# A mixed head of key, value and first query tile, constants in one array, and token rows for the norm on ScalarE's DMA queue

### What does this kernel compute?

```
h = rms_norm(x, norm_g)                      # x: 4096 tokens x 1024, mean of squares over the 1024
q, k, v, z_a, u_b, z_b, g_a, g_b = split(h @ w_in)
attn = windowed_gqa(q, k, v, sink) * silu(z_a)          # 8 heads of 64, 2 key heads, |t-s| <= 128
pool = multiscale_pool(u_b, pool_w, pool_scale) * silu(z_b)
merged = sigmoid(g_a) * (attn @ w_branch_a) + sigmoid(g_b) * (pool @ w_branch_b)
out = rms_norm(x + merged @ w_out, final_norm_g)        # all in float32
```

### What does the change do?

The diff puts the first query tile into the head, in steps between those of keys and values, and loads the early weights in ten pieces (keys and values in quarters, queries in halves). The warm-up is 512, 512, 512 and 128 columns instead of 512, 512, 128 and 128. The squares are no longer taken from the transposed chunks: ScalarE issues six loads of 128x1024 token rows (512 KB each) between its high parts of chunks 6 and 7, and squares each with a sum along the row, which gives the mean of squares directly. The adds on GpSimd and VectorE and the small matmuls go. The transposes of 1/rms stand inside the third query tile. The edge mask, the sink, the pool scale and the counts come in one 128x78 load, the final gain in a later one.

```diff
-EARLY = 2
-CONSTANTS_AT = INDEX[("q", 3)]
-HALF = D // 2
+EARLY = 3
+EARLY_PIECES = (("k", 0), ("v", 0), ("q", 0), ("k", 1), ("v", 1), ("k", 2), ("v", 2), ("q", 1), ("k", 3), ("v", 3))
+EARLY_TILE = {"k": 0, "v": 1, "q": 2}
+EARLY_CHUNKS = {"k": 2, "v": 2, "q": 4}
+CONSTANTS_AT = INDEX[("za", 0)]
+FINAL_GAIN_AT = INDEX[("u", 1)]
...
-        square = [u_flat[:, 0:HT], u_flat[:, HT:2 * HT],
-                  sums[:, :, :].rearrange("p a b -> p (a b)")[:, 0:HT], rstd_row[:, :]]
-        ssq = scratch[:, :, :].rearrange("p a b -> p (a b)")[:, 0:HT]
+        rows = [u_flat[:, 0:D], u_flat[:, D:2 * D], sums[:, :, :].rearrange("p a b -> p (a b)")[:, 0:D]] +               [arena_f[:, m * D:(m + 1) * D] for m in range(3)]
...
         def split_count(w):
-            return EARLY + w + 1
+            return len(EARLY_PIECES) + max(w - EARLY + 1, 0)
         def raw_count(w):
-            return 16 * (w // RAWS + 1 - (w % RAWS < EARLY))
-        def early(w, half):
-            cols = slice(half * HALF, (half + 1) * HALF)
+            return 16 * (w // RAWS)
...
             def load_constants():
-                sp.dma_start(edges[:, :], edge_mask.to_broadcast([P, 2])).then_inc(const_in, 16)
-                sp.dma_start(sink[:, :], attn_sink.to_broadcast([P, NH])).then_inc(const_in, 16)
-                with nc.allow_non_contiguous_dma("512 values, once"):
-                    sp.dma_start(half_scale[:, :], pool_scale.rearrange("g p -> p g"))\
-                      .then_inc(const_in, 16)
-                sp.dma_start(recip[:, :, :, :].rearrange("p g s e -> p (g s e)"),
-                             edge_counts.to_broadcast([P, NG * 2 * EDGE])).then_inc(const_in, 16)
-                sp.dma_start(g_final[:, :], final_g.to_broadcast([P, D])).then_inc(const_in, 16)
-            for half in range(2):
-                for w in range(EARLY):
-                    load_early(w, half)
-                    load_input(EARLY * half + w)
-            for k in range(2 * EARLY, KD):
-                load_input(k)
-            load_weight(2)
+                sp.dma_start(const[:, :], consts).then_inc(const_in, 16)
+            def load_final_gain():
+                sp.dma_start(g_final[:, :], final_g.to_broadcast([P, D])).then_inc(final_in, 16)
+            load_early(("k", 0))
+            load_input(0)
+            load_early(("v", 0))
+            load_input(1)
+            load_early(("q", 0))
+            load_early(("k", 1))
+            load_early(("v", 1))
+            load_input(2)
+            load_input(3)
+            load_early(("k", 2))
+            load_early(("v", 2))
+            load_input(4)
+            load_early(("q", 1))
+            load_input(5)
+            load_early(("k", 3))
+            load_early(("v", 3))
+            load_input(6)
+            load_input(7)
             for w in range(RAWS, NW):
                 if w == CONSTANTS_AT:
                     load_constants()
+                if w == FINAL_GAIN_AT:
+                    load_final_gain()
...
-            pool.wait_ge(warmed, 1)
-            for k in range(1, KD // 2):
-                pool.wait_ge(squared, k + 1)
-                if k > 1:
-                    pool.wait_ge(summed_first, k - 1)
-                nc.gpsimd.tensor_tensor(ssq, square[0] if k == 1 else ssq, square[k],
-                                        ALU.add).then_inc(summed_first, 1)
...
-            def input_square(k):
-                if k >= KD // 2:
-                    act.wait_ge(summed_first, max(k - KD // 2, 1))
-                nc.scalar.activation(square[k % (KD // 2)], xt[:, k, :], ACT.Square).then_inc(squared, 1)
+            def load_rows(m):
+                if m == 3:
+                    act.wait_ge(h_lo_done, 4)
+                act.dma_start(rows[m], x_rows[m * P:(m + 1) * P, :]).then_inc(rows_in[m], 16)
+            def row_square(m):
+                act.wait_ge(rows_in[m], 16)
+                nc.scalar.activation(rows[m], rows[m], ACT.Square, scale=D ** -0.5,
+                                     accum_out=x_mean[:, m:m + 1]).then_inc(squared, 1)
             act.dma_start(g_col[:, :], norm_g_t).then_inc(gain_in, 16)
             act.wait_ge(made, 1)
-            nc.scalar.activation(ones_r[:, :], ones[:, :], ACT.Copy).then_inc(ones_done, 1)
+            nc.scalar.activation(x_ms[:, :], minus_half[:, :], ACT.Copy).then_inc(table_in, 1)
             act.wait_ge(gain_in, 16)
             input_hi(0)
             act.wait_ge(split_hi, 1)
-            split_early(1, 0)
+            split_early(("v", 0))
             input_hi(1)
-            split_early(0, 1)
+            split_early(("q", 0))
+            split_early(("k", 1))
+            split_early(("v", 1))
             input_hi(2)
-            split_early(1, 1)
-            for k in range(3, KD):
-                input_hi(k)
-                input_square(k - 3)
-            split(2)
-            for k in range(KD - 3, KD):
-                input_square(k)
+            input_hi(3)
+            split_early(("k", 2))
+            split_early(("v", 2))
+            input_hi(4)
+            split_early(("q", 1))
+            input_hi(5)
+            split_early(("k", 3))
+            split_early(("v", 3))
+            input_hi(6)
+            for m in range(NT):
+                load_rows(m)
+            input_hi(7)
             act.wait_ge(made, 5)
             nc.scalar.activation(dist, dist, ACT.Abs).then_inc(dist_abs, 1)
-            def sum_hi():
-                act.wait_ge(summed, KD // 2)
-                nc.scalar.activation(ss_hi, ssq, ACT.Copy).then_inc(ss_hi_done, 1)
             def keep_rstd():
                 act.wait_ge(rstd_turned, 1)
                 for t in tiles:
                     split(INDEX[t] + AHEAD)
+            row_square(0)
+            row_square(1)
             split(INDEX[("k", 0)] + AHEAD)
-            sum_hi()
+            for m in range(2, NT):
+                row_square(m)
             split(INDEX[("v", 0)] + AHEAD)
...
-            for k in range(3, KD):
-                input_lo(k)
-            split(2)
-            for k in range(KD // 2 + 1, KD):
-                dve.wait_ge(squared, k + 1)
-                if k > KD // 2 + 1:
-                    dve.wait_ge(summed, k - KD // 2 - 1)
-                nc.vector.tensor_tensor(square[0], square[0], square[k - KD // 2], ALU.add).then_inc(summed, 1)
-            dve.wait_ge(summed, KD // 2 - 1)
-            dve.wait_ge(summed_first, KD // 2 - 1)
-            nc.vector.tensor_tensor(ssq, ssq, square[0], ALU.add).then_inc(summed, 1)
-            def sum_lo():
-                dve.wait_ge(ss_hi_done, 1)
-                nc.vector.tensor_tensor(ss_lo, ssq, ss_hi.bitcast(F32), ALU.subtract)\
-                  .then_inc(ss_lo_done, 1)
+            input_lo(3)
+            split_early(("k", 2))
+            split_early(("v", 2))
+            input_lo(4)
+            split_early(("q", 1))
+            input_lo(5)
+            split_early(("k", 3))
+            split_early(("v", 3))
+            input_lo(6)
+            input_lo(7)
             split(INDEX[("k", 0)] + AHEAD)
-            sum_lo()
             def constants():
                 dve.wait_ge(const_in, 16 * N_CONST)
                 dve.wait_ge(const_done, 3)
             def mean_squares():
-                dve.wait_ge(ss_reduced, 1)
-                nc.vector.tensor_scalar(x_ms[:, :], ssq_bank[:, 0:8 * NT:8], 1.0 / D, EPS, ALU.mult,
+                dve.wait_ge(table_in, 1)
+                dve.wait_ge(squared, NT)
+                nc.vector.tensor_scalar(x_ms[:, :], x_mean[:, :], 1.0, EPS, ALU.mult,
                                         ALU.add).then_inc(x_ms_done, 1)
...
-            def reduce_squares():
-                pe.wait_ge(ss_lo_done, 1)
-                pe.wait_ge(ones_done, 1)
-                for m in range(NT):
-                    tok = slice(m * P, (m + 1) * P)
-                    dst = ssq_bank[:, 8 * m:8 * m + 8]
-                    nc.tensor.matmul(dst, ss_hi[:, tok], ones_r[:, :], start=True, stop=False)
-                    ins = nc.tensor.matmul(dst, ss_lo[:, tok], ones_r[:, :], start=False, stop=True)
-                ins.then_inc(ss_reduced, 1)
+                def first_queries(k):
+                    pe.wait_ge(split_lo, early_split("q", k))
+                    dense(("q", 0), range(k, k + 1))
+                keys_and_values(0)
+                keys_and_values(1)
+                first_queries(0)
+                first_queries(1)
+                keys_and_values(2)
+                for k in range(3, KD):
+                    keys_and_values(k)
+                    first_queries(k - 1)
+                first_queries(KD - 1)
             def turn_rstd():
                 pe.wait_ge(rstd_wide, 1)
             pe.wait_ge(made, 4)
             pe.wait_ge(warm, 1)
-            for n in (T, T, P, P):
-                ins = nc.tensor.matmul(bank[4][:, 0:n], ident[:, :], scratch[:, 0, 0:n], start=True, stop=True)
```

(126 more changed lines are left out.)

### Where does the old version spend its time?

One profiled execution on the slowest core, in us unless ns is written; L12 is line 12 of the kernel. 1 busy time (PEld: TensorE's weight loads), 2 busy tenths in 40 slices (PEclk: granted clock), 3 DMA queues, 4 the chain that ended last, 5 costly groups with the idle time before them and its releaser, 6 DMA issues.

```text
span 342.8 us, 4196 instructions; the slowest of 8 cores (340.5 to 342.8 us)
## 1 busy us (share of the span) xinstructions
PE 332.8 (97%) x1596; PEld 276.1 (81%) x1596; DVE 208.2 (61%) x341; ACT 162.4 (47%) x290; POOL 52.9 (15%) x49
## 2 busy tenths in 40 slices
PE   7899999999999999999999999999999999999992
PEld 4787888889898998988788888888888888888881
DVE  3589567766788989986645535353535353712444
ACT  3594497345778978876533131313232232412222
POOL 1072111000206347164600000000000000000010
PEclk9999999999999999999999999999999999999997
DMA  7982222223010221203384351323232332340023
GB/s 190 272 279 69 115 73 115 67 77 110 8 44 19 64 70 61 71 20 90 107 240 166 115 184 61 125 65 120 70 116 77 109 100 85 118 129 0 32 93 122
DMA packets 12213, 34.67 MB, mean 101 GB/s; under 512 B 2336, under 2 KB 2848, under 8 KB 12192
## 3 DMA queue, kind: packets, MB, share of 16 engines
q1 hardware_dynamic: 11904, 34.12, 31.2%
q10 hardware_dynamic: 288, 0.27, 0.2%
HBM read 32.29 MB, written 2.10 MB: 100 GB/s over the span
## 4 chain that ended last, share of the span: by engine, by line
PE 87%; DMA 3%; DVE 3%; issue 2%; ACT 2%; SPq 1%; POOLq 0%; POOL 0%; ACTq 0%
PE bank L1061 25%; PE bank L1063 25%; PE bank L1062 25%; DMA arena_f<-in_x_t 3%; PE bank L1170 3%; DVE h_lo L729 2%; PE bank L1155 2%; PE bank L1157 2%; PE bank L1183 2%; PE bank L1182 2%; ACT h_hi L492 1%; SPq L307 0%; ACT u L504 0%; SPq L311 0%; DVE w_lo L723 0%
## 5 line engine op out<-in xcount | busy, mean ns | idle before, releaser
L1061 PE MATMUL bank<-h_hi,w_hi 128*128 128x512 f32 (+1 forms) x288 | 107.8, 374 | 0.4 <-DVE w_lo L723 0.4
L1063 PE MATMUL bank<-h_hi,w_lo 128*128 128x512 f32 (+1 forms) x288 | 106.7, 370 | 0.0
L1062 PE MATMUL bank<-h_lo,w_hi 128*128 128x512 f32 (+1 forms) x288 | 106.7, 370 | 0.0
L723 DVE TENSOR_TENSOR w_lo<-raw,w_hi 128x1024 fp32r<-128x1024 f32 (+1 forms) x52 | 61.7, 1194 | 47.3 <-ACT w_hi L487 47.3
L1061 PEld LDWEIGHTS bank<-h_hi,w_hi 128*128 128x128 f32 x288 | 54.3, 188 | 10.0 <-DVE w_lo L723 0.8
L1063 PEld LDWEIGHTS bank<-h_hi,w_lo 128*128 128x128 f32 x288 | 54.3, 189 | 9.9
L1062 PEld LDWEIGHTS bank<-h_lo,w_hi 128*128 128x128 f32 x288 | 54.3, 189 | 9.3
L487 ACT ACTIVATE w_hi<-raw 128x1024 fp32r<-128x1024 f32 (+1 forms) x52 | 50.9, 989 | 14.7 <-PE bank L1063 14.6
L590 ACT ACTIVATE arena_f<-arena_f 128x512 f32<-128x512 f32 x16 | 10.1, 632 | 45.5 <-DVE arena_f L824 45.5
L824 DVE TENSOR_TENSOR arena_f<-bank,rstd_row 128x512 f32<-128x512 f32 x26 | 17.8, 686 | 17.6 <-PE bank L1063 17.6
L474 POOL TENSOR_TENSOR y_rstd<-y_ms,minus_half 128x1 f32<-128x1 f32 x4 | 2.2, 550 | 165.0 <-DVE y_ms L960 165.0
(11 more groups left out here) (144 smaller groups left out, 511.4 us busy)
## 6 DMA issues: line engine op xcount, KB each, us to landing
raw<-in_w_in SPq DMA_DIRECT2D x32, 512.0 KB, 3.7
raw<-in_w_ab SPq DMA_DIRECT2D x8, 512.0 KB, 3.8
raw<-in_w_out SPq DMA_DIRECT2D x8, 512.0 KB, 3.7
arena_f<-in_x_t SPq DMA_DIRECT2D x8, 384.0 KB, 11.0
arena_f<-in_x SPq DMA_DIRECT2D x4, 512.0 KB, 5.0
out<-arena_f SPq DMA_DIRECT2D x6, 256.0 KB, 2.2
raw<-in_w_in SPq DMA_DIRECT2D x4, 256.0 KB, 5.8
g_final<-in_final_g SPq DMA_DIRECT2D x1, 512.0 KB, 7.0
```

The source lines that it names most:

```text
L723: nc.vector.tensor_tensor(w_lo[:, w % SPLITS, 0:n], raw[:, w % RAWS, 0:n], w_hi[:, w % SPLITS, 0:n].bitcast(F32), ALU.subtract).then_inc(s ...
L1061: nc.tensor.matmul(dst, a[0], b[0], start=start, stop=False)
L1062: nc.tensor.matmul(dst, a[0], b[1], start=False, stop=False)
L1063: return nc.tensor.matmul(dst, a[1], b[0], start=False, stop=stop)
```

### How fast was the old version?

| | before |
|---|---|
| time, median of 3 runs | 345.56 us (344.75 to 345.69) |
| the profiled execution | 344.56 us, span 342.8 us on core 6 |
| spans of the cores | 340.5 to 342.8 us |
| busy: TensorE, VectorE, ScalarE, GpSimd | 332.8, 208.2, 162.4, 52.9 us |
| share of TensorE in the chain that ended last | 87% |
| TensorE's waits that have a releaser | 1.6 us for the identity, 1.4 for h_hi, 0.4 for w_lo, 0.2 for h_lo |
| the 12 small matmuls of the squares | from 34.02 to 35.28 us |

### Did it help?

New time over old: 1.0291, so slower.

The changed kernel takes 355.33 us (median of 4 runs, 353.76 to 356.45) against 345.15 us before it (4 runs): 1.0291 times as long, 95% interval 1.0247 to 1.0335. The spans of the cores are 349.4 to 353.2 us (before: 340.5 to 342.8).

The account below looks back on a forecast made before the run. TensorE, busy 97% of the span, was taken as the bound. Its earlier savings went into waits for rows: transposes near 40.4 instead of 38.16 us, second gate tile 0.4 us later, hence 345.9 us, range 342.8 to 349.0.

Parts of the forecast that it names:

- the work of TensorE shrinks: Ahead of the third query tile: twelve small matmuls (1.3 us) go and input waits are filled, bringing TensorE there some 4 us sooner.
- the last rows land near 34.4 us: Token-row loads: from about 19 us, rows and three weight tiles, 4.72 MB, take 15.4 us at 307 GB/s.
- the transposes start 6 us behind the last rows: Third query tile: square 1.1, mean to widening 2.3, low part 1.2, two steps 1.4 us; transposes near 40.4 us.
- 1.9 us of slack: Second gate tile: before, its low part was ready at 56.46 us, 18.3 after the transposes; TensorE took it at 58.33.
- The strongest way to the slower side: Row loads: two queues on eight cores get only 250 GB/s, rows land near 38 us, time 349.5 us; slower overall 0.40.

### Why was the prediction wrong, point by point?

**The outcome.** The forecast was 345.9 us, no clear change, with a range up to 349.0; measured were 355.33 us against 345.15. The main cause is the one that the forecast named, at a size that it had not given it: the norm waits for 3.15 MB of token rows, which share the DMA engines with the weight tiles. Without these loads, with columns of the input squared in their place, the kernel took 345.01 us, so they carry all of the 10.2 us. With half of their bytes and as many loads it took 348.0 us.

**That the work of TensorE shrinks and could bring it to the third query tile 4 us sooner.** Without the row loads it did: TensorE was there at 36.0 us in the mean of the cores, against 40.1 in the kernel before. With them it was there at 44.6 us. TensorE did come to the second query tile 1.4 us sooner (31.15 instead of 32.52 us; on core 0 30.4 instead of 32.9), but it then waited 2.9 to 4.9 us there on seven of the eight cores, since ScalarE makes that tile's high part behind the second square, whose rows landed at 30 to 33 us. The forecast did not look at this wait.

**That the last rows land near 34.4 us.** This is the step that failed. The rate was nearly right: 307 GB/s were forecast and 291 measured on the slowest core. The start was wrong. The forecast let the rows and the next three weight tiles fill the engines from 19 us on, when the input was to be in. ScalarE issued the rows behind the high part of chunk 6, from 20.0 to 20.7 us on, its queue was taken by the six issues for 3.2 to 5.3 us, and SyncE could issue the weight tiles only from 20.2 to 21.2 us on, when the low parts of the early pieces had freed the raw buffers. So from 20 to 22.5 us the engines moved only 82 GB/s on the slowest core, and they were busy with rows and weights from 22.5 instead of 19 us: 3.5 us. With the rows on SyncE's queue, right behind the input, they moved 392 GB/s in that stretch. A gate tile of 0.52 MB, which the forecast's sum had left out, came on top (issued at 33.5 us, 1.8 us at that rate), and the lower rate made another 0.8 us. That is 6.1 of the 6.9 us by which the last rows came late on the slowest core, at 41.3 us. On the fastest cores they landed at 38.4 us.

**That the transposes start 6 us behind the last rows.** Nearly right. From the last rows to the transposes it took 7.4 us on the slowest core and 6.4 on core 0. The order that the forecast described is real: with the third query tile's split ahead of the last squares and of the mean the transposes came 3.65 us sooner and the profiled execution took 351.35 us. What it left out is the clock. On the slowest core, after a wait of 6.6 us, the granted clock was 0.54 and then 0.50, which is 1.2 GHz, matmuls of 512 columns took 0.63 instead of 0.39 us, and the two steps ahead of the transposes took 2.7 us where the forecast had 1.4. The Trainium skill, "TensorE: Matmul & The Clock Gate", Part 1, has the engine run at half its 2.4 GHz after it was idle; the trace agrees, with 0.50. As a cause it is small: with matmuls of a constant in the waits the transposes followed the mean of squares after 4.94 instead of 5.51 us, and the kernel took 353.47 us.

**That behind the transposes there is 1.9 us of slack.** In part wrong. At the second gate tile the sum held: without the row loads TensorE took its low part on core 0 18.35 us behind the transposes, after a wait of 0.71 us, and the forecast had 18.3. But another wait of 0.97 us, for the row maxima, stood behind it at the first scores and was not in the sum; the kernel before has neither wait on that core. Over eight kernels with eight cores each, the span ended 303.8 to 305.3 us after the start of the transposes, whatever was done ahead of them. So 9.4 us later transposes made the mean span 9.1 us longer: the slack was 0.3 us, where the forecast took 1.9 us off.

**The strongest way to the slower side.** It was two queues that get only 250 GB/s, with rows at 38 us and 349.5 us. The rows did land that late, at 38.4 to 41.3 us, but at 291 GB/s and from a late start. The time was 5.8 us above that sum. On the slowest core the rows came 3.3 us after the 38 us, the transposes another 1.4 us late, and the slack of 1.9 us wasn't there; these are 6.6 us, as far as terms read from one execution can be added to a median. "DMA: Bandwidth & Descriptors" of the Trainium skill, section "Issuing engines are not separate DMA queues", says that DMAs of any issuing engine run on the same 16 DMA engines. The traces agree: on the slowest core, with all rows on SyncE's queue the rate was 313 to 392 GB/s at a busy share of the 16 engines of 0.95 to 1.05, with rows and weights on two queues it was 188 to 385 at 0.77 to 1.05, and the kernel with one queue was 3 us faster. So the second queue brought no rate; the order of the loads changed, too, so the 3 us are not the price of a second queue.

**What stays open.** The mixed head with the norm of before, no rows loaded, took 349.59 us, 1.0134 times the kernel before. So with that norm the head costs 4.5 us, where the forecast had the head only save time. By its traces the wait for the second query tile (1.9 to 3.6 us) makes its start 1.0 us later in the mean, and matmuls at a clock that fell to 0.50 add 3.3 us up to the transposes; that is read from rows, and no run kept the clock up in that kernel. With the rows and weights on two queues the rate on the slowest core was as low as 188 GB/s in one stretch; why stays open. The single array of constants was not tried alone.

### What carries over to other kernels?

Find the one event that the rest of the program hangs on, here the transposes of 1/rms, and forecast its time on every core; in these eight kernels the end of the span followed it one to one, within 1.5 us. The loads that replaced arithmetic on idle engines were paid here from the moment when they could be issued, at the rate that all queues share, and with everything that was queued in the meantime. So forecast when a load can be issued: which instruction of its queue stands ahead of it, and when its buffer comes free. Where an in-order engine has a split that others need behind work that waits for a DMA, one late load holds up two chains: the same loads cost 3.7 us less with the split ahead.

### What was not expected of the hardware?

A DMA issue on ScalarE's queue took 0.41 us for the gain at the start, but 0.34 to 2.19 us for each of the six row loads on the slowest core (up to 2.46 us on another), and they held back the high part of chunk 7 by 3.90 us there. A wait of 2.86 us (core 0, 30.4 to 33.3 us) already cost TensorE its clock: 0.80 in the window from 32.5 us and 0.52 in the next, during which it worked without a pause. The length of the wait alone did not decide it: on core 2 of the same execution a wait of 3.29 us (31.3 to 34.6 us) was followed by 1.00 in both windows from 32.5 us.
